# Output stage with early row loads, filler matmuls, another order of its matmuls and two banks at its end; first stage with another order of loads and projections

**Profiler page.** The page is one execution under the profiler, slowest core; times in us unless marked ns, Lnnn a source line. Parts: engine busy times, 40 slices in busy tenths (PEclk is TensorE's granted clock), DMA queues, the critical chain, the costliest instruction groups (busy, mean ns, idle before and its releaser), DMA issues.

```text
span 2224.1 us, 51141 instructions; the slowest of 8 cores (2201.6 to 2224.1 us)
## 1 busy us (share of the span) xinstructions
PE 1971.3 (89%) x16372; PEld 1095.9 (49%) x16372; DVE 1344.0 (60%) x2090; ACT 1500.1 (67%) x2266; POOL 926.7 (42%) x915
## 2 busy tenths in 40 slices
PE   2998999989988999599879989998998889985998
PEld 0455666545555565244434456664455555652443
DVE  2674454536789256688836644544567881666885
ACT  1568999746688567567633499996557875774663
POOL 2793110145412165377836711101453122644774
PEclk9999999989999999599999999999999999996999
DMA  9115000010654676596650050001007547755874
GB/s 188 49 39 79 11 9 11 11 30 4 129 166 138 130 171 173 163 266 224 201 119 1 1 82 11 9 11 37 1 7 155 160 132 135 185 150 174 265 258 152
DMA packets 199591, 235.75 MB, mean 106 GB/s; under 512 B 43036, under 2 KB 152604, under 8 KB 197288
## 3 DMA queue, kind: packets, MB, share of 16 engines
q1 hardware_dynamic: 148808, 199.84, 28.7%
q0 software_dynamic: 50528, 32.64, 11.5%
HBM read 185.65 MB, written 75.76 MB: 118 GB/s over the span
## 4 chain that ended last, share of the span: by engine, by line
PE 66%; DVE 9%; issue 8%; ACT 8%; DMA 7%; POOL 1%; DVEq 0%; ACTq 0%; SPq 0%; POOLq 0%; another core or an unknown queue 0%; PEldq 0%; PEld 0%
PE psall L528 17%; PE psall L828 11%; PE psall L1511 7%; PE psall L811 7%; PE psall L1892 5%; DMA arena<-w_in 4%; PE psall L1537 3%; PE psall L1022 2%; DVE arena L2016 2%; ACT arena L869 2%; ACT arena L1112 2%; PE psall L996 2%; DMA arena<-na_tab 2%; PE psall L1556 2%; PE psall L1530 2%
## 5 line engine op out<-in xcount | busy, mean ns | idle before, releaser
L528 PE MATMUL psall<-arena 128*128 128x512 bf16 x2048 | 472.0, 390 | 57.9 <-DMA arena<-w_in 37.0
L869 ACT ACTIVATE arena<-psall 128x1024 bf16<-128x1024 f32 x512 | 476.9, 1052 | 16.2 <-PE psall L811 15.0
L528 PEld LDWEIGHTS psall<-arena 128*128 128x128 bf16 x2048 | 200.6, 100 | 301.7 <-issue 85.9
L828 PE MATMUL psall<-arena 128*128 128x129 bf16 x4096 | 333.5, 223 | 10.1 <-DVE arena L900 5.5
L828 PEld LDWEIGHTS psall<-arena 128*128 128x128 bf16 x4096 | 236.4, 98 | 136.7 <-issue 132.2
L1892 PE MATMUL psall<-arena 128*128 128x512 bf16 x1024 | 244.8, 384 | 25.7 <-DVE arena L1984 22.9
L1140 DVE TENSOR_TENSOR arena<-arena 128x640 bf16<-128x640 f32 (+1 forms) x256 | 198.7, 811 | 34.9 <-ACT arena L1112 31.7
L811 PE MATMUL psall<-arena 64*128 64x512 bf16 x1024 | 201.6, 386 | 12.8 <-ACT arena L869 9.6
L879 POOL TENSOR_SCALAR arena<-arena 128x4 f32<-128x4 f32 x32 | 15.7, 489 | 449.4 <-DVE arena L918 449.4
L727 POOL TENSOR_TENSOR arena<-arena 128x16 f32<-128x16 f32 x64 | 191.5, 2992 | 10.1 <-POOL arena L724 1.1
L1462 POOL TENSOR_TENSOR arena<-arena 128x512 bf16<-128x512 f32 x128 | 134.1, 1076 | 128.3 <-ACT arena L1628 97.1
(11 more groups left out here) (197 smaller groups left out, 3536.3 us busy)
## 6 DMA issues: line engine op xcount, KB each, us to landing
arena<-x SPq DMA_DIRECT2D x48, 512.0 KB, 5.9
arena<-na_tab SPq DMA_DIRECT2D x16, 1344.0 KB, 8.4
arena<-w_in POOLq DMA_DIRECT2D x20, 1024.0 KB, 20.7
sz_d<-arena SPq DMA_DIRECT2D x64, 256.0 KB, 2.6
xs_d<-arena SPq DMA_DIRECT2D x64, 256.0 KB, 3.3
arena<-xs_d SPq DMA_DIRECT2D x32, 512.0 KB, 4.7
arena<-s_d SPq DMA_DIRECT2D x64, 256.0 KB, 5.2
arena<-sz_d SPq DMA_DIRECT2D x32, 512.0 KB, 6.1
```

Of the source, the lines that this page charges most:

```text
L528: t = e.matmul(out, c.hdnT[:, k, tt * 128:(tt + 1) * 128], w, start=(k == 0), stop=(k == 7))
L828: t = e.matmul(c.bank(4 + bk)[:, off:off + 129], D.Pt[i % 3][:, a * 128:(a + 1) * 128], D.V[:, kt, h, :], start=(kt == 0 and off == 0), st ...
L869: e.activation(out=D.Pt[i % 3], in_=c.psall[:, (i % 2) * 1024:(i % 2 + 1) * 1024], func=AF.Exp).then_inc(c.a_P, 1)
```

**Starting point.**

| | us |
|---|---|
| median of three runs (lowest, highest) | 2227.51 (2226.81, 2228.54) |
| the profiled execution, its time | 2225.63 |
| its span, first to last instruction (core 5) | 2224.1 |
| spans of the eight cores | 2201.6 to 2224.1 |
| PE busy | 1971.3 (89%) |
| DVE busy | 1344.0 (60%) |
| ACT busy | 1500.1 (67%) |
| POOL busy | 926.7 (42%) |

**Task.**

```python
hdn = _rmsnorm(x, norm_w[i])
u = jnp.einsum('bld,de->ble', hdn, w_in[i])
y_ssd = _ssd_branch(...)    # chunks of 128 tokens, 16 heads, both directions
y_diff = _diff_branch(...)  # differential attention: q/k norm, rotary, softmax over all tokens
y_na = _na_branch(...)      # neighbourhood attention on a 32 x 64 grid
y = jnp.concatenate([y_ssd, y_diff, y_na], axis=-1)
x = x + jnp.einsum('ble,ed->bld', y, w_out[i])
```

**Patch.** In the first stage, the parameter loads are split. q/k norm and cosines (`rot_par_sp`) stand ahead of x tile 2. SP then waits for the k weights before it asks for x tile 3 and all that follows. lambda and subln (`lam_par_sp`) come ahead of x tile 5, the zero stores ahead of x tile 7. DVE builds the rotary tables after the scaling of q and k of tile 0, and the lambda part at tile 8. The projections follow a written order (`proj_order`): q/k of tiles 0, 1, 2, then q/k 3 and v/gate 0, q/k 4 and v/gate 1 and 2, q/k 5 with 3 and 4, q/k 6 with 5 and 6, and from tile 7 on as before. The transposes of tile tt+2 stand directly behind q/k of tile tt; ACT copies them directly behind the squares. For the other stages the order stays as it was.

In the output stage, the row loads of chunks 0 and 1 are issued at the end of the stage before; norm_w of the next layer is loaded behind the loads of chunk 2 instead of first, and DVE waits for it at its first use. 14 fillers follow PE's last work ahead of the barrier, and in units 0 to 4, which have no out projection, 5 fillers stand at the place of each of its halves. yo2 stands ahead of Y. The last four halves alternate between bank 0 and bank 4, with a wait for the add of the half before the previous one only.

```diff
@@ -409,10 +409,13 @@
     hdn_load(c, e, 0)
     e.dma_start(out=H.nwb, in_=c.norm_w[0:1, :].partition_broadcast(128)).then_inc(c.s_cst, 16)
     hdn_load(c, e, 1)
+    rot_par_sp(c, e, 0)
     hdn_load(c, e, 2)
-    diff_par_sp(c, e, 0)
+    e.wait_ge(c.w_qkvg[1], 16)
     for tt in range(3, NT):
-        if tt == 4:
+        if tt == 5:
+            lam_par_sp(c, e, 0)
+        if tt == 7:
             e.wait_ge(c.s_ceps, 5)
             e.dma_start(out=c.s_d[0][0], in_=H.z0).then_inc(c.w_sn, 16)
             e.dma_start(out=c.s_d[1][NT - 1], in_=H.z0).then_inc(c.w_sn, 16)
...
 
-QK_FIRST = ((0, 0), (0, 1), (1, 0), (1, 1))
-
-
-def vg_first(u):
-    return ((0, 2), (1, 2), (0, 3), (1, 3)) if u == 2 else ((0, 2), (0, 3), (1, 2), (1, 3))
+QK, VG = (0, 1), (2, 3)
+
+
+def proj_order(u):
+    parts = lambda js, *tiles: [(t, j) for t in tiles for j in js]
+    if u == 0:
+        first = [parts(QK, 0), parts(QK, 1), parts(QK, 2), parts(QK, 3) + parts(VG, 0), parts(QK, 4) + parts(VG, 1, 2),
+                 parts(QK, 5) + parts(VG, 3, 4), parts(QK, 6) + parts(VG, 5, 6)]
+    elif u == 2:
+        first = [parts(QK, 0, 1) + [(0, 2), (1, 2), (0, 3), (1, 3)], []]
+    else:
+        first = [parts(QK, 0, 1) + parts(VG, 0, 1), []]
+    return first + [parts(QK + VG, s) for s in range(len(first), NT)]
+
+
+ORDER = [proj_order(u) for u in range(2 * NL)]
+AHEAD = [0, 6, 4, 6]
+DONE = [[x for s in o for x in s if x[1] >= 1] for o in ORDER]
 
 
 def q_done(u, tt, j):
-    if u >= 1 and tt < 2:
-        return 3 * u * NT + (tt + 1 if j == 1 else 3 + vg_first(u).index((tt, j)))
-    return 3 * (u * NT + tt) + j
+    return 3 * u * NT + DONE[u].index((tt, j)) + 1
 
 
...
-        if tt < NT:
-            if u == 0:
-                e.wait_ge(c.h_T, tt + 1)
-            if u >= 1 and tt == 0:
-                for t2, j in vg_first(u) if u == 2 else vg_first(u)[2:]:
-                    prep_proj(c, e, u, t2, j)
-            elif u == 0 or tt >= 2:
-                for j in range(4):
-                    prep_proj(c, e, u, tt, j)
-            if dec:
-                dec_pe(c, e, u // 2, tt)
-            if u == 0 and tt + 2 < NT:
+        if u == 0 and tt < NT:
+            e.wait_ge(c.h_T, tt + 1)
+        for t2, j in ORDER[u][tt][AHEAD[u] if tt == 0 else 0:] if tt < NT else ():
+            prep_proj(c, e, u, t2, j)
+            if u == 0 and j == 1 and tt + 2 < NT:
                 hdn_turn(c, e, tt + 2)
+        if dec and tt < NT:
+            dec_pe(c, e, u // 2, tt)
         if tt >= lag:
             if dec and tt - lag == NT - 2:
                 e.wait_ge(c.q_v, (u + 1) * NT)
...
-                for j in range(3):
-                    na_tab_act(c, e, u // 2, 0, j)
-        if u == 0 and tt + 2 < NT:
-            hdn_copy(c, e, tt + 2)
+        for t2, j in ORDER[u][tt] if tt < NT else ():
+            if j == 1:
+                prep_sq(c, e, P, u, t2)
+                if u == 0 and tt + 2 < NT:
+                    hdn_copy(c, e, tt + 2)
+            elif j == 2:
+                prep_v(c, e, u, t2, vview)
+            elif j == 3:
+                prep_g(c, e, P, u, t2)
+        if u % 2 == 1 and tt < NT:
+            dec_act(c, e, u // 2, tt)
+        if u % 2 == 1 and tt == NT - 1:
+            for j in range(3):
+                na_tab_act(c, e, u // 2, 0, j)
         if tt >= lag:
...
@@ -672,9 +674,10 @@
             e.tensor_tensor(out=P.t[p % 2].rearrange("p (g d) -> p g d", d=64), in0=qk_bank(c, p).rearrange("p (g d) -> p g d", d=64),
                             in1=bc(P.ss[p % 3].unsqueeze(2), [128, 16, 64]), op=ALU.mult).then_inc(c.q_t, 1)
         if rope and p == 0:
-            if u >= 1:
-                diff_par_dve(c, e, u // 2)
-            e.wait_ge(c.q_tab, 9 * (u // 2) + 8)
+            rot_par_dve(c, e, u // 2)
+            e.wait_ge(c.q_tab, 9 * (u // 2) + 6)
+        if rope and p == 8:
+            lam_par_dve(c, e, u // 2)
         if rope and tt >= 2:
             prep_sum(c, e, P, u, tt - 2)
         if rope and 0 <= p < NT:
...
+def rot_par_sp(c, e, l):
     D = c.D
     e.dma_start(out=D.wqk, in_=c.diff_qk_norm[l:l + 1, :].partition_broadcast(128)).then_inc(c.q_par, 16)
     e.dma_start(out=D.cs_sb, in_=c.cs_tab.rearrange("(t p) c -> p t c", p=128)).then_inc(c.q_par, 16)
-    e.dma_start(out=D.lamb, in_=c.diff_lambda[l:l + 1, :].partition_broadcast(128)).then_inc(c.q_par, 16)
-    e.dma_start(out=D.swb, in_=c.diff_subln[l:l + 1, :].partition_broadcast(128)).then_inc(c.q_par, 16)
-
-
...
+    e.dma_start(out=D.lamb, in_=c.diff_lambda[l:l + 1, :].partition_broadcast(128)).then_inc(c.s_cst, 16)
+    e.dma_start(out=D.swb, in_=c.diff_subln[l:l + 1, :].partition_broadcast(128)).then_inc(c.s_cst, 16)
+
+
+
+def rot_par_dve(c, e, l):
+    D = c.D
+    e.wait_ge(c.q_par, 16 * (3 * l + 2))
     e.tensor_scalar(out=D.wqk[:, 0:64], in0=D.wqk[:, 0:64], scalar1=0.125, scalar2=None, op0=ALU.mult).then_inc(c.dve_step, 1)
     c.n_dve += 1
     e.wait_ge(c.dve_step, c.n_dve)
@@ -765,6 +771,12 @@
                         op=ALU.mult).then_inc(c.q_tab, 1)
         e.tensor_tensor(out=TS[:, :, 32:64], in0=D.cs_sb[:, :, 96:128], in1=bc(w[:, 0:32].unsqueeze(1), [128, NT, 32]),
                         op=ALU.mult).then_inc(c.q_tab, 1)
+
+
+def lam_par_dve(c, e, l):
+    D = c.D
+    lam_init = 0.8 - 0.6 * math.exp(-0.3 * l)
+    e.wait_ge(c.s_cst, 32 * (l + 2))
     lam3 = D.lamb.rearrange("p (a b d) -> p a b d", a=2, b=2)
     e.tensor_tensor(out=D.prod, in0=lam3[:, :, 0, :], in1=lam3[:, :, 1, :], op=ALU.mult).then_inc(c.dve_step, 1)
     c.n_dve += 1
...
@@ -1600,6 +1612,7 @@
                     t = e.transpose(c.bank(OUT[i]).bitcast(BF16)[:, j * 128:(j + 1) * 128],
                                     S.BT[i // 2][:, tt * 128:(tt + 1) * 128], c.ident)
                 t.then_inc(c.c_out, 1)
+    fill(c, e, c.bank(4), 14)
 
 
 def cv_pre(c, e, l, n, tb):
@@ -1787,6 +1800,9 @@
             e.wait_ge(c.c_ev, 4 * (l * NUN + conv_unit(n)) + i + 1)
             e.dma_start(out=c.xs_d[i * 4:(i + 1) * 4, :, x * 128:(x + 1) * 128].rearrange("t p c -> p t c"),
                         in_=S.xst[x % 3][:, i * 4:(i + 1) * 4, :]).then_inc(c.c_xst[x % 3], 16)
+    e.wait_ge(c.s_rind, 32 * (l + 1))
+    for ci in range(2):
+        mo_rows(c, e, ci)
     for x in (5, 6, 7):
         e.wait_ge(c.c_xst[x % 3], xst_loads(l, x))
     for d in range(2):
@@ -1817,17 +1833,19 @@
     return (m // 2, m % 2) if 0 <= m < NU else None
 
 
+def mo_rows(c, e, ci):
+    for q in range(4):
+        e.dma_start(out=c.Rr[ci % 2][32 * q + 24:32 * q + 27, :], in_=c.csp_d[ci, q]).then_inc(c.m_R[ci % 2], 16)
+
+
 def mo_sp(c, e, l, xsrc, xdst):
     S, O = c.S, c.O
-    if l + 1 < NL:
-        e.dma_start(out=O.nwb, in_=c.norm_w[l + 1:l + 2, :].partition_broadcast(128)).then_inc(c.o_nw, 16)
     for ci in range(NT + 5):
         if ci < NT:
             U = l * NU + 2 * ci
             if ci >= 2:
                 e.wait_ge(c.m_A, 2 * (U - 2))
-            for q in range(4):
-                e.dma_start(out=c.Rr[ci % 2][32 * q + 24:32 * q + 27, :], in_=c.csp_d[ci, q]).then_inc(c.m_R[ci % 2], 16)
+                mo_rows(c, e, ci)
             if ci >= 3:
                 e.wait_ge(c.m_Xb, U - 4)
                 e.wait_ge(c.m_t3, U - 4)
@@ -1836,6 +1854,8 @@
                 e.wait_ge(c.m_yo2, U - 4)
             for d in range(2):
                 e.dma_start(out=S.Sc[ci % 3][:, d, :], in_=c.s_d[d][ci]).then_inc(c.m_Sc[ci % 3], 16)
+            if ci == 2 and l + 1 < NL:
+                e.dma_start(out=O.nwb, in_=c.norm_w[l + 1:l + 2, :].partition_broadcast(128)).then_inc(c.o_nw, 16)
         if 1 <= ci < NT + 1:
             cz = ci - 1
             if cz >= 2:
...
 
+def out_bank(c, m):
+    return c.bank(0 if m > NU - LAG and (m - NU + LAG) % 2 else 4)
+
...
+    m = 2 * tt + n
     if ks[0] == 0:
         if T + n >= 1:
-            e.wait_ge(c.o_add, 2 * T + n)
+            e.wait_ge(c.o_add, 2 * T + n - (1 if m > NU - LAG else 0))
         if n == 0:
             e.wait_ge(c.m_ys, l * NU + 2 * tt + 2)
             e.wait_ge(c.o_y[tt // 2 % 2], 16 * (4 * l + tt // 4 + 1))
...
@@ -1910,7 +1935,11 @@
             e.matmul(c.bank(6), S.CT[g][:, tok], S.Sc[ci % 3][:, 0, g * 512:(g + 1) * 512]).then_inc(c.m_yo1, 1)
         if out_half(u):
             mo_out(c, e, l, *out_half(u), range(8))
+        elif u < LAG:
+            fill(c, e, c.bank(4), 5)
         if u < NU:
+            e.wait_ge(c.m_ya, U + 1)
+            e.matmul(c.bank(6), S.CT[g][:, tok], S.Sc[ci % 3][:, 1, g * 512:(g + 1) * 512]).then_inc(c.m_yo2, 1)
             Y = c.bank(5)
             e.wait_ge(c.m_t3, U + 1)
             if u >= 1:
@@ -1923,11 +1952,10 @@
                 t = e.matmul(Y[:, h * 64:(h + 1) * 64], S.Mt[u % 2][:, h, :], S.Xb[u % 3][:, h * 64:(h + 1) * 64],
                              start=False, stop=True, skip_group_check=True)
             t.then_inc(c.m_Y, 1)
-            e.wait_ge(c.m_ya, U + 1)
```

(14 more changed lines are left out.)

37 lines of the change are left out of this document (9 added, 28 removed).

**Estimate beforehand.** TensorE was taken as the bound, so gains lie where it stands still or runs at its lower clock. 0 + 3.6 + 5.6 + 14.3 + 5.9 = 29.4 us off the median 2227.51 gives 2198, range 2188 to 2208.

**After the run.** The kernel now needs 1.1% less time.

The changed kernel takes 2203.59 us (median of 4, lowest 2199.74), the kernel before 2228.03 in the same runs. The ratio is 0.9888, 95% interval 0.9875 to 0.9902: 25.0 us less, between 21.8 and 27.9. The forecast was 2198, 29.4 less, with 2188 to 2208 as its own range. The sum was 4.4 too large, within the interval 1.5 to 7.6, and most of that lies in the first stage, which was put at nothing and lost some 4.

The account below looks back on a forecast made before the run.

Parts of the forecast that it names:

- Yo2 ahead of Y: Output stage: DVE gets its second product 0.44 earlier; gain 8.4 us in layer 1 and 5.9 in layer 0.
- 0.05 for the extra waits of every second: Output stage, layer 1: allowance above the 5.22 matmul stream, bringing a unit from 5.58 down to 5.27.
- then DVE's norm product still delays the add: Output stage, layer 0: limit left once DVE's 0.48 wait goes, so 0.42 is gained in each of 12 tiles.
- The two banks: End of output stage: four gaps of 0.94 shrink to 0.1 each; gain 3.3 in layer 1, 2.6 in layer 0.
- three lie ahead of the v weights' load that sets its end: End of output stage, layer 0: only three of the four shortened gaps count, giving 2.6.
- K: First stage: arrival of the k weights, forecast up to 6.0 us earlier, at 38.6, with bounds 44.6 and about 33.
- this is done near K+6: First stage: x tile 3, requested only at K and loading in 4.7, is squared by ACT near 6 us after K.
- from K+31 PE no longer waits: First stage: from 31 us after K, v and gate are there and DVE is ahead; the end comes at K+139.
- only move ahead of v: First stage: the transposes of x tiles change place in PE's order and add nothing.
- The first stage loses: Rival, chance 0.17: x tile 3 shares engines with v and gate, lands 6 to 8 us later, PE stands; time 2205.
- Mid-stage keeps its pace: Rival, chance 0.13: in the output stage another wait, of DVE or DMA, replaces the one removed; time 2212.
- the denser stream: Rival, chance 0.04: PE's clock falls under denser matmuls; at 0.91 all gains are eaten, at 0.89 time is 2236.

Follow-up runs that it names:

- e1: Kernel before with the output stage's part of the change alone, first stage as before: 2196.39 us, ratio 0.9871 to the kernel before.
- e7: Changed kernel with x tile 3 asked for ahead of the wait for the k weights and rotary tables built ahead of the loop: ratio 0.9857 to the kernel before.
- e5: Changed kernel with x tile 3 asked for ahead of the wait for the k weights: ratio 0.9880 to the kernel before.

**Why the prediction was right, and where it missed.**

*Output stage.* The forecast was 29.4, and that part alone gave 28.7 (e1). That is right as a sum, and part of it is luck: terms that are off in size nearly cancel.

- Yo2 ahead of Y was put at 14.3: measured 8.5, with 6.5 and 4.6 by the traces. In layer 1 "with that gone M is ready before PE asks for A" held, as PE's wait at A is gone. The term that was too small is "0.05 for the extra waits of every second": that unit takes 0.22 more than the stream, so 5.33 on average and not 5.27. In layer 0 "only the 0.48 wait of the odd one goes" held too, but "then DVE's norm product still delays the add" took it at its old length. It grew by 0.30, and 0.14 a tile was left of 0.42. What the term lacked in waits, layer 0 got back in part from fewer drops of the clock, which was not forecast.
- The two banks were put at 5.9 and gave 6.9. The gap was read from the idle time and not from start to start, so it is 4.4 in layer 1 and not 3.3. In layer 0, 4.6 less the 1.9 at the gate weights comes near the 2.6 forecast. That "three lie ahead of the v weights' load that sets its end" is right in that a weight load takes part of the gain, but it is the gate's, and it takes it because the two loads are asked for closer together.
- Fillers in the units were put at 5.6 and gave 5.1.
- The entry was put at 3.6; its own stretches shrank by 2.1 and 1.1.

*First stage.* Here a step failed. K was forecast to come 6.0 earlier, at 38.6, and came 7.2 earlier by the mean (34.3 for 41.5) and at 33 on core 5. What followed K grew by more. By the mean, the stage ended 133.8 behind K before and 145.0 after, 11.2 more, where 6.4 had been forecast (139 for 132.6). On core 5, "this is done near K+6" came out at K+8.1 for the landing of x tile 3 alone, "from K+31 PE no longer waits" as K+35 (67.99), and the 108 from there to the end as 111.5. Of the latter, four waits of about 1 us for DVE's scale account for most: the turns of the x tiles now stand between q/k and v, where PE has no slack for them, and were put at nothing ("only move ahead of v").

*The rivals.* "The first stage loses" is what happened in sign, but not by its mechanism in its size: x tile 3 did not land 6 to 8 later than I took, but 2 later after K, and in the clock of the stage earlier than forecast (41.2 for 44.6). The rest is the chain behind it. "Mid-stage keeps its pace" is half true in layer 0. DVE is the wait there, at the add, not at A. The fillers did raise the clock, and the denser stream kept 1.00 where it ran at 0.99. By the rule of the Trainium skill that I had weighed (TensorE: Matmul & The Clock Gate, Part 1) the stream would have been held at 0.81; with eight cores at it, this execution shows 1.00 and does not agree.

What stays open: whether e7's first stage is worth its 4.6 in time. By the ratios it is 6.9 under the changed kernel, and e1 3.8. But neither interval lies clear of the changed kernel's, and kernels with half of e7's edits can't be ranked by their times at all. Nor does any kernel here keep the scales of the x tiles away from POOL's products, which cost 3.3 to 4.2 a core in the changed kernel.

**To carry to other kernels.**

Before a queue is reordered to fetch one operand sooner, look for the transfer that ends the wait last: here the gate weights, at 58.34, not the k weights, and they came no sooner by the mean. What was pushed back for the sake of the k weights (an x tile that four engines work on in turn) came to be the chain. Where two steps wait for one buffer, read the gain from start to start of the work, not from the idle time shown. When a wait is taken out, ask what the instruction behind it will now run beside: here an earlier product of DVE met one of POOL and grew. And an engine at its lower clock in a latency-bound start is raised by fillers only if they are dense up to the work itself: 5 and 5 in the units do it, 14 ahead of a gap of 7 us do nothing that can be told.

**What the runs showed of the hardware.**

Windows of two cores in e5, the same stretch, both with PE nearly always busy (core 2, then core 0):

```profile
80.00:180.00 100.00, 100.00 (x496) 47.21 (x495) 62.51 (x48) 49.60 (x68) 68.24 (x54) 0.81 0.10 33
```
```profile
80.00:180.00 100.00, 94.79 (x560) 48.00 (x568) 69.97 (x57) 55.75 (x76) 80.87 (x63) 1.00 0.10 33
```

Cores 2 and 3 were granted 0.81 there, 16 matmuls took 4.37 for 3.62, and their projections ended at 193.7 and 195.3; the six others ran at 1.00. From 2105 to the end it was cores 0 and 1 that had 0.81 (halves of 177.4 and 176.7 for 162.1), and cores 2 and 3 ran at full clock. In the changed kernel all eight show 1.00 between 80 and 180. 0.81 is the 13/16 that the Trainium skill names (TensorE: Matmul & The Clock Gate, Part 1) for three or more busy cores of a die. The level is there, but in the fourteen executions profiled here it came in one, and to two cores of the four at a time; the others show 0.98 to 1.00 on every core between 100 and 170. The execution of 2395.32 of the changed kernel, with 0.84 to 0.85 on all four cores of a die over its whole length, looks more like a whole die held, but it has no trace. What calls the level is open.

DVE's scale of an x tile takes 1.28 by itself and 2.30 beside POOL's product, in the changed kernel on core 5:

```profile
56.46 2.30 DVE L478 SCALAR_TENSOR_TENSOR arena<-arena 128x1024 bf16<-128x1024 f32 x1
58.69 1.21 DVE L704 TENSOR_REDUCE arena<-arena 128x16 f32<-128x1024 f32 x1
```
```profile
55.35 2.33 POOL L739 TENSOR_TENSOR arena<-arena 128x512 f32<-128x512 f32 x1 [2.20 <-DVE arena L772]
57.66 2.25 POOL L741 TENSOR_TENSOR arena<-arena 128x512 f32<-128x512 f32 x1
```

The scale ends 1.1 after POOL's first product does, as if it had begun only then, while the reduction beside the second product keeps its 1.21. The norm's product of the output stage does the same: it ends 1.1 behind POOL's, whether it began 0.31 or 0.60 ahead of that end. SBUF — State Buffer in the Trainium skill (Who interferes with whom) says that an operation of DVE with two inputs in SBUF contends with one of GpSimd that reads SBUF, that the one that comes second waits, and that a reduction never contends. The scale, which has two such inputs, and the reduction agree with that.

Each of the four turns at which PE of core 5 waits follows a scale of 2.30 to 2.32. In the kernel before the scale is that long in 2 of 16 tiles, and PE waits at none of its turns; in the changed kernel it is in 7 to 9 of 16, by core.
